# A mixture-of-experts router and its first expert: choice by tile, x split in two float32r parts on the side, lists and gates between units

## The chip, the core and the metric

The kernel runs on one core of a Trainium2 chip. The core has five engines that run their own instruction streams and wait for each other through semaphores: TensorE (matmul, PE in the rows; its weight loads are PEld), VectorE (DVE), ScalarE (ACT), GpSimd (POOL) and SyncE (SP, which issues the weight transfers here). The metric is the device time of one execution in microseconds, the median of several; the times below are positions in one profiled execution, counted from its start.

## What is computed

Three transformer blocks on 256 tokens of 1024 features, in float32: two layers of a hybrid mixer (the second with a mixture of experts) and a further block. What the change touches is the mixture of experts of the second layer:

```python
def moe_swiglu(x, w_router, w_gate, w_up, w_down):
    xt = x.reshape(B * S, D)                                  # 256 x 1024
    logits = (xt @ w_router).astype(jnp.float32)              # 256 x 8
    top_v, top_i = lax.top_k(logits, TOP_K)                   # 2 of 8 experts a token
    top_w = jax.nn.softmax(top_v, axis=-1)
    gates = jnp.sum(jax.nn.one_hot(top_i, N_EXPERTS) * top_w[..., None], axis=1)
    y = jnp.zeros((B * S, D), jnp.float32)
    for e in range(N_EXPERTS):
        y = y + gates[:, e:e + 1] * swiglu(xt, w_gate[e], w_up[e], w_down[e])
    return y
```

`swiglu` is `(silu(x @ w_gate) * (x @ w_up)) @ w_down` with a width of 3584.

## The kernel before

**Precision.** A float32 product is made of three float32r matmuls (`mm3`, lines 488 to 490): each operand is split in a high part (a float32r copy) and a low part (the difference). The weights come as chunks of 128x2048 through a ring of six buffers (`raw`, SyncE), ScalarE writes the high part into a ring of three slots (`whi`, line 1167), VectorE the low part (`wlo`, line 1559). A chunk's `raw` buffer is free after its low part, its slot after the matmuls that use it.

**The normalisation ahead of the router** (`layer_norm`, `ln_by_tile`) works on two tiles of 128 tokens. Each tile is transposed on TensorE (line 513), its high part `xth` copied by ScalarE (1203), its low part `xtl` subtracted by VectorE (1590). Between the tiles VectorE also splits the first expert's first chunk.

**The router** (its matmuls appear at lines 488 to 490 with 128x8 results): x is the stationary operand, the 8 columns of router weights move, so the logits come out with tokens in partitions. VectorE copies both tiles' logits (2040), compares each token's eight logits pairwise and counts (2047 to 2055): the two largest are chosen. Then, in one chain, each step waiting for the one before (`link`): the exponentials of ScalarE, their sum, the gates (2058 to 2063), the place of each token in its expert's list (2067, 2069) from five small matmuls with a triangle and with ones (1062 to 1066), and a flag that says whether an expert has more than 128 tokens (2070, 2071). All engines read that flag and branch. The branch taken here runs the experts on gathered rows, 128 a time.

**The first expert's rows** are gathered by TensorE: a one-hot matrix (1756) times x in full float32 (`gather_first`, 656), into two PSUM banks, one for each half of the features; ScalarE and VectorE write their high and low parts (`gathered`, 1278 and 1707). The other experts' rows go by GpSimd through a table in memory: four indirect transfers (445) that wait for the lists of rows (`rows_of_choices`, 1786 to 1801), and for each expert a load (431).

**An expert** is 14 units of 256 features. In a unit TensorE makes 24 gate and up matmuls, 12 down matmuls of the unit before, and turns the unit's product (693). ScalarE makes three high parts, the silu (1291) and the high part of the turned product (1297); VectorE three low parts, the product (1725) and the low part of the turned product (1731). The order of each engine is written out by hand in its own `unit` and `expert`; a unit's third low part stands between the product and the turned product's low part. The last expert's rows are put back by a matmul with a gated one-hot (1764), which TensorE transposes behind unit 0 of expert 0 (`turn_gates`, 700) and ScalarE copies (1308).

## Time and profile before

| | |
|---|---|
| median of 3 runs | 2162.11 us (2161.14 to 2162.51) |
| the profiled execution | 2161.23 us, span 2159.4 us |
| TensorE busy | 2044.5 us (95%) |
| VectorE busy | 1515.0 us (70%) |
| ScalarE busy | 1246.3 us (58%) |
| GpSimd busy | 73.5 us (3%) |
| last projection matmul before the router's normalisation starts | 479.13 |
| first expert matmul | 511.64 |

Busy shares are averages over stages with different limits. Read the stage that the change touches: an engine that waits has an idle time before its next instruction, and the row names what ended it. A matmul's duration in a row includes the time in which it runs down the pipeline; the distance between two starts is what a matmul costs in a row of them. PEclk is the granted clock of TensorE as a share of 2.4 GHz: 0.50 is 1.2 GHz.

### The profile page before, as it was taken

How to read it: one execution, taken by the hardware profiler on the slowest of the kernel's cores; microseconds unless marked ns; L12 is line 12 of the kernel's file. 1: busy time of each engine (PE TensorE's matmuls, PEld its weight loads, DVE VectorE, ACT ScalarE, POOL GpSimd, SP SyncE). 2: the span in 40 equal slices, each digit the busy share in tenths (PEclk: the TensorE clock that was granted, in tenths of full speed). 3: DMA queues.
4: the chain of work that ended last, by engine and by line, in shares of the span. 5: the costliest groups of instructions: out<-in, count | busy, mean ns of one | idle time of the engine just before them, and what ended most of it. 6: DMA issues, size and time to landing. Idle time of an engine off the chain costs nothing.

```text
span 2159.4 us, 26354 instructions
## 1 busy us (share of the span) xinstructions
PE 2044.5 (95%) x9606; PEld 1694.9 (78%) x9606; DVE 1515.0 (70%) x1528; ACT 1246.3 (58%) x1305; POOL 73.5 (3%) x84
## 2 busy tenths in 40 slices
PE   6989998988999999999999999997999988989997
PEld 6868887877888888888888888875888766877886
DVE  5675545776898899988988988996555644445553
ACT  5444344544777777777777777775343544434443
POOL 1010000001000000000000000410000000000000
PEclk9999999997999999999999999998999967999999
DMA  7347554236999999999999999994555322424550
GB/s 310 123 153 244 185 187 145 103 118 248 366 378 377 385 384 372 385 377 383 376 385 373 382 372 373 410 368 180 193 192 184 146 98 78 169 97 170 183 189 20
DMA packets 78375, 548.72 MB, mean 254 GB/s; under 512 B 8961, under 2 KB 8961, under 8 KB 15841
## 3 DMA queue, kind: packets, MB, share of 16 engines
q1 hardware_dynamic: 72576, 519.77, 63.8%
q0 software_dynamic: 5712, 27.77, 3.4%
q8 instruction: 58, 0.95, 0.2%
q14 instruction: 29, 0.23, 0.0%
HBM read 540.68 MB, written 10.49 MB: 255 GB/s over the span
## 4 chain that ended last, share of the span: by engine, by line
PE 90%; DVE 6%; ACT 2%; issue 1%; DMA 0%; POOL 0%; DVEq 0%; ACTq 0%; POOLq 0%
PE ps L488 28%; PE ps L490 27%; PE ps L489 27%; DVE wlo L1559 1%; PE ps L693 1%; PE ps L625 1%; PE ps L504 1%; DVE resid L1618 0%; ACT whi L1167 0%; PE ps L890 0%; PE ps L911 0%; DVE r L1614 0%; ACT xth L1185 0%; PE ps L777 0%; PE ps L918 0%
## 5 line engine op out<-in xcount | busy, mean ns | idle before, releaser
L1559 DVE TENSOR_TENSOR wlo<-raw,whi 128x2048 fp32r<-128x2048 f32 (+3 forms) x504 | 1140.6, 2266 | 341.0 <-ACT whi L1167 336.5
L1167 ACT ACTIVATE whi<-raw 128x2048 fp32r<-128x2048 f32 (+3 forms) x504 | 949.8, 1886 | 232.2 <-PE ps L490 229.7
L488 PE MATMUL ps<-whi,xth 128*128 128x512 f32 (+2 forms) x1872 | 747.9, 400 | 22.0 <-DVE xtl L1590 5.8
L490 PE MATMUL ps<-whi,xtl 128*128 128x512 f32 (+2 forms) x1872 | 728.6, 389 | 0.0
L489 PE MATMUL ps<-wlo,xth 128*128 128x512 f32 (+2 forms) x1872 | 727.1, 388 | 0.0
L488 PEld LDWEIGHTS ps<-whi,xth 128*128 128x128 f32 x1872 | 356.2, 190 | 94.4 <-issue 15.1
L490 PEld LDWEIGHTS ps<-whi,xtl 128*128 128x128 f32 x1872 | 355.8, 190 | 72.5
L489 PEld LDWEIGHTS ps<-wlo,xth 128*128 128x128 f32 x1872 | 356.9, 191 | 65.2
L488 PE MATMUL ps<-whi,hth 128*128 128x512 f32 (+2 forms) x736 | 287.5, 391 | 7.3 <-DVE htl L1685 4.5
L490 PE MATMUL ps<-whi,htl 128*128 128x512 f32 (+2 forms) x736 | 285.9, 388 | 0.0
L489 PE MATMUL ps<-wlo,hth 128*128 128x512 f32 (+2 forms) x736 | 285.2, 388 | 0.0
L488 PEld LDWEIGHTS ps<-whi,hth 128*128 128x128 f32 x736 | 138.5, 188 | 37.6 <-issue 6.9
L490 PEld LDWEIGHTS ps<-whi,htl 128*128 128x128 f32 x736 | 138.6, 188 | 28.4
L489 PEld LDWEIGHTS ps<-wlo,hth 128*128 128x128 f32 x736 | 138.6, 188 | 27.0
L1291 ACT ACTIVATE prob<-ps 128x256 f32<-128x256 f32 x112 | 43.0, 384 | 90.1 <-PE ps L490 90.1
L1297 ACT ACTIVATE hth<-ps 128x256 fp32r<-128x256 f32 x112 | 43.0, 384 | 84.6 <-PE ps L693 84.6
L1257 ACT ACTIVATE hth<-ps 128x512 fp32r<-128x512 f32 x33 | 19.7, 598 | 101.0 <-PE ps L625 101.0
L1252 ACT ACTIVATE prob<-ps,rstd 128x256 f32<-128x256 f32 x44 | 18.4, 470 | 79.4 <-PE ps L490 79.4
L1685 DVE TENSOR_TENSOR htl<-ps,hth 128x512 fp32r<-128x512 f32 x33 | 22.8, 691 | 52.4 <-ACT hth L1257 52.4
L1725 DVE TENSOR_TENSOR probt<-prob,ps 128x256 f32<-128x256 f32 x112 | 46.4, 414 | 2.8 <-ACT prob L1291 2.8
L1677 DVE SCALAR_TENSOR_TENSOR probt<-prob,rstd,ps 128x256 f32<-128x256 f32 x44 | 19.2, 477 | 41.6 <-ACT prob L1252 41.6
L1731 DVE TENSOR_TENSOR htl<-ps,hth 128x256 fp32r<-128x256 f32 x112 | 46.8, 418 | 0.0
(331 smaller groups left out, 1271.2 us busy)
## 6 DMA issues: line engine op xcount, KB each, us to landing
raw<-in_stream SPq DMA_DIRECT2D x481, 1024.0 KB, 6.9
raw<-in_stream SPq DMA_DIRECT2D x8, 768.0 KB, 4.8
bc<-in_rows POOLq DMA_DIRECT2D x5, 1024.0 KB, 5.1
slot_rows<-in_blank POOLq DMA_DIRECT2D x7, 512.0 KB, 9.2
kc<-slot_rows POOLq DMA_DIRECT2D x7, 512.0 KB, 8.4
sum_rows<-r POOLq DMA_DIRECT2D x7, 512.0 KB, 9.2
raw<-in_stream SPq DMA_DIRECT2D x4, 832.0 KB, 4.8
raw<-in_stream SPq DMA_DIRECT2D x4, 640.0 KB, 3.9
```

The source lines that it names most:

```text
L488: pe.matmul(o, ah, bh, start=start, stop=False, skip_group_check=True)
L489: pe.matmul(o, ah, bl, start=False, stop=False, skip_group_check=True)
L490: return pe.matmul(o, al, bh, start=False, stop=stop, skip_group_check=True)
L504: m = pe.transpose(ps[banks[k // 2]][:, (k % 2) * S + t * P:(k % 2) * S + (t + 1) * P], src[:, t, k * P:(k + 1) * P], ident)
L625: m = pe.transpose(ps[2][:, k * S + t * P:k * S + (t + 1) * P], hs[:, t, k * P:(k + 1) * P], ident)
L1167: act.activation(whi[:, c.split, 0:c.width], raw[:, c.raw, 0:c.width], ACT.Copy).then_inc(hi_done, 1)
L1291: act.activation(sg[:, 0, :], ps[0][:, 0:FU], ACT.Silu).then_inc(sem("e_sg"), 1)
L1297: act.activation(hth[:, 0:2, 0:P], ps[1][:, 0:2 * P].rearrange("p (k s) -> p k s", k=2), ACT.Copy).then_inc(sem("e_hh"), 1)
L1559: dve.tensor_tensor(wlo[:, c.split, 0:c.width], raw[:, c.raw, 0:c.width], f32(whi[:, c.split, 0:c.width]), ALU.subtract).then_inc(lo_done, 1)
L1685: dve.tensor_tensor(htl[:, 0:2, :], ps[2][:, :].rearrange("p (k s) -> p k s", k=2), f32(hth[:, 0:2, :]), ALU.subtract).then_inc(unit_sem(n ...
L1725: dve.tensor_tensor(hs[:, 0, :], sg[:, 0, :], ps[0][:, FU:2 * FU], ALU.mult).then_inc(sem("e_h"), 1)
L1731: dve.tensor_tensor(htl[:, 0:2, 0:P], ps[1][:, 0:2 * P].rearrange("p (k s) -> p k s", k=2), f32(hth[:, 0:2, 0:P]), ALU.subtract).then_inc( ...
```

## The change

The router's weights become the stationary operand and 128 tokens move, so the logits come out with the 8 experts in partitions; ScalarE copies them to SBUF, and one transpose for each tile brings them back. Tile 0's choice is made as soon as tile 1's x is written, tile 1's afterwards. The gates, the lists and the shares are taken out of the chain: the count of the flag comes first, the places inside the branch, the lists behind unit 1, the gates and the gated one-hot behind unit 5, the shares behind units 6 and 7, the way back behind unit 8. The transposes of the gated one-hot move from behind unit 0 to behind unit 5.

While the router runs, ScalarE writes the high part of x's rows into the slot that the router's chunk leaves, and GpSimd the low part. The one-hot is float32r now, and the first expert is gathered from both parts into four banks, which ScalarE alone copies.

```diff
@@ GpSimd, exchange_rows
                 pool.sem_inc(sem("y_kept"), 2)
+                for t in range(T):
+                    pool.wait_ge(sem("rt_halved"), t + 1)
+                    pool.tensor_tensor(row_lo[t], x[:, t, :], f32(row_hi[t]), ALU.subtract).then_inc(sem("rt_halves"), 1)
                 pool.wait_ge(sem("blank"), 16 * (NE - 1))
@@ TensorE, gather_first
-                    for k in range(4):
-                        for t in range(T):
-                            m = pe.matmul(ps[4 + g][:, k * P:(k + 1) * P], x[:, t, (4 * g + k) * P:(4 * g + k + 1) * P],
-                                          onehot[:, t, :], start=(t == 0), stop=(t == T - 1))
-                    m.then_inc(sem("e_ga"), 1)
+                    for rows, bank, signal in ((row_hi, 4, "e_first"), (row_lo, 6, "e_ga")):
+                        for k in range(4):
+                            for t in range(T):
+                                m = pe.matmul(ps[bank + g][:, k * P:(k + 1) * P],
+                                              rows[t][:, (4 * g + k) * P:(4 * g + k + 1) * P], onehot[:, t, :],
+                                              start=(t == 0), stop=(t == T - 1))
+                        m.then_inc(sem(signal), 1)
@@ TensorE, expert
                         turn(0)
-                        turn_gates()
                     else:
                         unit(e, q, 0, base, rounds, U_E * e)
                     unit(e, q, 1, base + 3, rounds, U_E * e + 1)
                     for lo_u, hi_u in ((2, 6), (6, 10), (10, U_E)):
                         if lo_u == 6:
+                            if isinstance(e, int) and e == 0:
+                                turn_gates()
@@ TensorE, router
-                            m = mm3(ps[4][:, t * NE:(t + 1) * NE], xth[:, k, t * P:(t + 1) * P],
-                                    xtl[:, k, t * P:(t + 1) * P], whi[:, c.split, k * NE:(k + 1) * NE],
-                                    wlo[:, c.split, k * NE:(k + 1) * NE], start=(k == 0), stop=(k == KD - 1))
-                    m.then_inc(used, 1)
+                            m = mm3(ps[4 + t][0:NE, 0:P], whi[:, c.split, k * NE:(k + 1) * NE],
+                                    wlo[:, c.split, k * NE:(k + 1) * NE], xth[:, k, t * P:(t + 1) * P],
+                                    xtl[:, k, t * P:(t + 1) * P], start=(k == 0), stop=(k == KD - 1))
+                        m.then_inc(used if t == T - 1 else sem("rt_first"), 1)
+                        pe.wait_ge(sem(f"rt_copied{t}"), 1)
+                        pe.transpose(ps[t][:, 0:NE], logits[:, t * P:(t + 1) * P], ident[0:NE, 0:NE]).then_inc(
+                            sem(f"rt_logits{t}"), 1)
@@ ScalarE, ln_by_tile (tile 0; the same for tile 1 behind the next chunk's high part)
+                if stage == "ln1_1":
+                    act.wait_ge(sem("rt_first"), 1)
+                    act.activation(logits[:, 0:P], ps[4][0:NE, 0:P], ACT.Copy).then_inc(sem("rt_copied0"), 1)
+                    act.wait_ge(*at(stage, "x", 1))
+                    act.activation(row_hi[0], x[:, 0, :], ACT.Copy).then_inc(sem("rt_halved"), 1)
                 split_tile(stage, 1)
@@ ScalarE, experts
-                    gathered(0, g, g + 1)
+                    for signal, done, dst, bank in (("e_first", "e_gh", xth, 4), ("e_ga", "e_gx", xtl, 6)):
+                        act.wait_ge(sem(signal), g + 1)
+                        act.activation(dst[:, 4 * g:4 * g + 4, 0:P], ps[bank + g][:, :].rearrange("p (k s) -> p k s", k=4),
+                                       ACT.Copy).then_inc(sem(done), 1)
@@ VectorE, new
+            def choose(t):
+                tri8 = const("tri8").rearrange("p (e f) -> p e f", e=NE)
+                dve.wait_ge(sem(f"rt_logits{t}"), 1)
+                link(dve.tensor_copy(lg[:, 0, t], ps[t][:, 0:NE]))
+                mine = lg[:, 0, t].unsqueeze(2).to_broadcast([P, NE, NE])
+                other = lg[:, 0, t].unsqueeze(1).to_broadcast([P, NE, NE])
+                dve.tensor_tensor(lg3[:, 0, t], other, mine, ALU.is_gt)
+                link(dve.tensor_tensor(lg3[:, 1, t], other, mine, ALU.is_equal))
+                link(dve.tensor_tensor(lg3[:, 1, t], lg3[:, 1, t], tri8, ALU.mult))
+                link(dve.tensor_tensor(lg3[:, 0, t], lg3[:, 0, t], lg3[:, 1, t], ALU.add))
+                link(dve.tensor_reduce(lg[:, 2, t], lg3[:, 0, t], AX, ALU.add))
+                return dve.tensor_scalar(lg[:, 3, t], lg[:, 2, t], 2.0, None, ALU.is_lt)
@@ VectorE, expert
                     unit(e, q, 1, base + 3, rounds, U_E * e + 1)
+                    if isinstance(e, int) and e == 0:
+                        rows_of_choices()
                     for lo_u, hi_u in ((2, 6), (6, 10), (10, U_E)):
                         if lo_u == 6:
+                            if isinstance(e, int) and e == 0:
+                                gates_of_choices()
+                                for t in range(T):
+                                    m = dve.tensor_scalar(gated[:, t], slots, lg[:, 6, t, NE - 1:NE], lg[:, 5, t, NE - 1:NE],
+                                                          ALU.is_equal, ALU.mult)
+                                m.then_inc(sem("rt_gated"), 1)
                             for j in range(lo_u, hi_u):
                                 unit(ahead, q, j, base + 3 * j, rounds, U_E * e + j)
+                                if e == 0 and j < lo_u + 2:
+                                    share_of_choice(j - lo_u)
+                                if e == 0 and j == lo_u + 2:
+                                    rows_back()
...
```

VectorE between the last split of x (`xtl`) and the choice (1590, 1559 and 2040 to 2055 before; `wlo` is the split of a weight chunk, `lg` the logits and choices, `qkt` the pairwise comparisons). Before:

```order
L1590 TENSOR_TENSOR xtl<-ps,xth 128x4x128 [waits xh] x2
L1559 TENSOR_TENSOR wlo<-raw,whi 128x2048 [waits hi_done]
L2040 COPY lg<-ps 128x16 [waits used]
L2041 TENSOR_REDUCE small<-lg 128x2 [waits dve_chain]
L2047 TENSOR_TENSOR qkt<-lg 128x64
L2048 TENSOR_TENSOR qkt<-lg 128x64
L2047 TENSOR_TENSOR qkt<-lg 128x64
L2048 TENSOR_TENSOR qkt<-lg 128x64
L2051 TENSOR_TENSOR qkt<-qkt,cst 128x64 [waits dve_chain]
```

And now, from the same place (1588 is the split of a weight chunk, 1626 to 1634 the choice of tile 1):

```order
L1619 TENSOR_TENSOR xtl<-ps,xth 128x4x128 [waits xh]
L1588 TENSOR_TENSOR wlo<-raw,whi 128x2048 [waits hi_done]
L1626 COPY lg<-ps 128x8 [waits rt_logits1]
L1629 TENSOR_TENSOR qkt<-lg 128x64 [waits dve_chain]
L1630 TENSOR_TENSOR qkt<-lg 128x64
L1631 TENSOR_TENSOR qkt<-qkt,cst 128x64 [waits dve_chain]
L1632 TENSOR_TENSOR qkt<-qkt 128x64 [waits dve_chain]
L1633 TENSOR_REDUCE lg<-qkt 128x8 [waits dve_chain]
L1634 TENSOR_SCALAR lg<-lg 128x8 [waits dve_chain]
```

The choice works on one tile there, the copy waits for the transposed logits, and the chunk split ahead of it is the first expert's first chunk, which stood between the tiles.

TensorE behind unit 5 of expert 0 (705 turns the unit's product, 755 is the end of a loop, 712 transposes the gated one-hot, 495 to 497 are the next unit). Now:

```order
L705 MATMUL ps<-cst,probt 128x128 [waits e_h]
L705 MATMUL ps<-cst,probt 128x128
L755 REGISTER_ALU
L755 COMPARE_AND_BRANCH
L712 MATMUL ps<-cst,h 128x128 [waits e_gx,rt_gated]
L712 MATMUL ps<-cst,h 128x128
L495 MATMUL ps<-whi,xth 128x512 [waits lo_done]
```

The two transposes that wait for `rt_gated` stood behind unit 0's turn and stand here now, ahead of unit 6's first matmul.

VectorE at the same place, behind unit 5 (1776 is the low part of the turned product, 1843 to 1847 the gates, 1796 the gated one-hot, 1588 the next unit's first chunk). Now:

```order
L1776 TENSOR_TENSOR htl<-ps,hth 128x2x128 [waits e_hh]
L1808 REGISTER_ALU
L1808 COMPARE_AND_BRANCH
L1843 TENSOR_TENSOR lg<-lg 128x16 [waits rt_exp]
L1844 TENSOR_REDUCE small<-lg 128x2 [waits dve_chain]
L1845 RECIPROCAL small<-small 128x2 [waits dve_chain]
L1847 TENSOR_SCALAR lg<-lg,small 128x8 [waits dve_chain]
L1847 TENSOR_SCALAR lg<-lg,small 128x8
L1796 TENSOR_SCALAR h<-h,lg 128x128 [waits dve_chain]
L1796 TENSOR_SCALAR h<-h,lg 128x128
```

The gates and the gated one-hot stood ahead of expert 0 and stand behind unit 5 here.

## Rows read from the trace of the kernel before

**Rows 1.** Stretches: us, busy by engine, granted clock, DMA share, GB/s

```profile
core 0: us, PE busy (x) PEld busy (x) DVE busy (x) ACT busy (x) POOL busy (x), PEclk, DMA share, GB/s
...
491.00:496.80 5.80, 5.28 (x24) 5.19 (x24) 3.41 (x4) 3.61 (x3) 0.00 (x0) 0.50 0.50 203
503.90:509.00 5.10, 5.10 (x24) 5.10 (x25) 3.40 (x19) 0.60 (x1) 0.95 (x1) 0.50 0.00 2
...
511.70:517.40 5.70, 5.68 (x24) 4.37 (x24) 2.69 (x3) 2.25 (x2) 1.53 (x2) 1.00 0.80 293
640.00:740.00 100.00, 100.00 (x455) 82.13 (x454) 90.05 (x64) 76.08 (x61) 1.07 (x2) 1.00 0.98 380
```

**Rows 2.** Order of time on TensorE: start, us, line, count, idle before and releaser

```profile
491.46 0.37 PE L488 MATMUL ps<-whi,xth 128*128 128x8 f32 x1 [0.56 <-DVE xtl L1590]
...
496.38 0.35 PE L490 MATMUL ps<-whi,xtl 128*128 128x8 f32 x1
499.00 0.59 PE L1062 MATMUL ps<-lg,h 128*128 128x8 f32 x2 [2.26 <-DVE lg L2055]
...
503.88 6.35 PE L656 MATMUL ps<-h,resid 128*128 128x128 f32 x32 [2.58 <-DVE h L1756]
511.64 0.50 PE L488 MATMUL ps<-whi,xth 128*128 128x512 f32 x1 [1.41 <-DVE xtl L1707]
...
521.98 0.50 PE L488 MATMUL ps<-whi,xth 128*128 128x512 f32 x1 [0.25 <-DVE wlo L1559]
```

**Rows 3.** Order of time on VectorE, router to first expert

```profile
493.36 2.29 DVE L1559 TENSOR_TENSOR wlo<-raw,whi 128x2048 fp32r<-128x2048 f32 x1 [1.11 <-ACT whi L1167]
496.78 0.17 DVE L2040 COPY lg<-ps 128x16 f32<-128x16 f32 x1 [1.12 <-PE ps L490]
...
498.77 0.17 DVE L2055 TENSOR_SCALAR lg<-lg 128x16 f32<-128x16 f32 x1
498.98 0.17 DVE L2058 TENSOR_TENSOR lg<-lg 128x16 f32<-128x16 f32 x1
...
499.59 0.23 DVE L2062 TENSOR_SCALAR lg<-lg,small 128x8 f32<-128x8 f32 x1
...
501.41 0.17 DVE L2067 SCALAR_TENSOR_TENSOR lg<-ps,lg 128x16 f32<-128x16 f32 x1 [0.87 <-PE ps L1066]
...
502.03 0.15 DVE L2071 TENSOR_SCALAR flag<-small 128x1 int32<-128x1 f32 x1
503.35 0.48 DVE L1756 TENSOR_SCALAR h<-h,lg 128x128 f32<-128x128 f32 x2 [1.16 <-issue]
...
511.50 0.60 DVE L1764 TENSOR_SCALAR h<-h,lg 128x128 f32<-128x128 f32 x2
```

**Rows 4.** Order of time on TensorE, a stretch at half clock, 256 columns

```profile
1881.84 0.42 PE L488 MATMUL ps<-xth,whi 128*128 128x256 f32 x1
1882.05 0.41 PE L489 MATMUL ps<-xtl,whi 128*128 128x256 f32 x1
```

**Rows 5.** Order of time on ScalarE

```profile
482.94 1.06 ACT L1215 ACTIVATE resid<-r 128x1024 f32<-128x1024 f32 x1
...
517.42 0.38 ACT L1291 ACTIVATE prob<-ps 128x256 f32<-128x256 f32 x1 [3.45 <-PE ps L490]
```

**Rows 6.** Order of time, GpSimd and VectorE beside each other near 1397

```profile
1396.26 2.58 POOL L461 TENSOR_TENSOR h<-h 128x1024 f32<-128x1024 f32 x1
...
1397.18 3.82 DVE L1559 TENSOR_TENSOR wlo<-raw,whi 128x2048 fp32r<-128x2048 f32 x1 [0.26 <-ACT whi L1167]
```

**Rows 7.** Order of time on GpSimd, its second transfer behind the normalisation

```profile
489.79 0.54 POOL L422 DMA_DIRECT2D h<-in_route  x1
```

**Rows 8.** Order of time, unit 5 of expert 0 into unit 6

```profile
561.43 0.48 PE L488 MATMUL ps<-whi,xth 128*128 128x512 f32 x1
...
563.20 0.42 DVE L1731 TENSOR_TENSOR htl<-ps,hth 128x256 fp32r<-128x256 f32 x1
```

**Rows 9.** Stretches around an idle time of TensorE, columns as in rows 1

```profile
1878.40:1880.50 2.10, 0.06 (x2) 0.06 (x1) 1.16 (x3) 2.04 (x6) 0.00 (x0) 1.00 0.73 293
...
1881.30:1884.60 3.30, 3.30 (x18) 3.30 (x17) 2.65 (x6) 2.47 (x3) 0.00 (x0) 0.51 0.03 12
```

More of the change, by code:

```diff
@@ L318, in program @@
         first_row, stays = route[:, 3, 0:NE], route[:, 3, NE:2 * NE]
-        onehot = hflat[:, a + 4 * P:a + 6 * P].rearrange("p (t s) -> p t s", t=T)
+        onehot = hth[:, 2, :].rearrange("p (t s) -> p t s", t=T)
+        row_slot = AT["router"] % SPLIT
+        row_hi, row_lo = ([w[:, row_slot, D * (1 - t):D * (2 - t)] for t in range(T)] for w in (whi, wlo))
         gated = hflat[:, a + 6 * P:a + 8 * P].rearrange("p (t s) -> p t s", t=T)
@@ L322, in program @@
         xs = kc[:, :, :, :].rearrange("p t h d -> p (t h d)")[:, 0:D]
+        logits = qkt[0:NE, 0, S:2 * S]
         gexp = qkt[:, 0, 0:U_MOE].rearrange("p (n t) -> p n t", t=T)
@@ L1449, in _ @@
                     advance(AT["router"] + LEAD)
+                    act.wait_ge(used, AT["router"] + 1)
+                    act.activation(logits[:, P:S], ps[5][0:NE, 0:P], ACT.Copy).then_inc(sem("rt_copied1"), 1)
+                    act.wait_ge(*at("ln1_1", "x", T))
+                    act.activation(row_hi[1], x[:, 1, :], ACT.Copy).then_inc(sem("rt_halved"), 1)
                     act.wait_ge(sem("rt_max"), 1)
@@ L1619, in layer_norm @@
                                              op0=ALU.mult, op1=ALU.add).then_inc(sem("x"), 1)
+                if stage == "ln1_1":
+                    link(choose(0))
                 if stage in BY_TILE:
@@ L1759, in experts @@
                 advance(first_chunk + LEAD - 1)
-                rows_of_choices()
-                for g in range(2):
-                    gathered(0, g, g + 1)
-                for t in range(T):
-                    m = dve.tensor_scalar(gated[:, t], slots, lg[:, 6, t, NE - 1:NE], lg[:, 5, t, NE - 1:NE],
-                                          ALU.is_equal, ALU.mult)
-                m.then_inc(sem("rt_gated"), 1)
                 expert(0, 0, 0)
@@ L1779, in experts, with places_of_choices, gates_of_choices, ends_of_choices @@
                             sem("resid"), 1)
+            def places_of_choices():
+                dve.wait_ge(sem("rt_rank"), 1)
+                link(dve.scalar_tensor_tensor(out=lg[:, 6], in0=ps[4][:, 32:48].rearrange("p (t e) -> p t e", t=T), scalar=1.0,
+                                              in1=lg[:, 3], op0=ALU.add, op1=ALU.mult))
+                dve.tensor_scalar(lg[:, 6], lg[:, 6], -1.0, None, ALU.add).then_inc(sem("rt_placed"), 1)
+                dve.wait_ge(sem("rt_placed"), 1)
+            def gates_of_choices():
+                dve.wait_ge(sem("rt_exp"), T)
+                link(dve.tensor_tensor(lg[:, 4], lg[:, 1], lg[:, 3], ALU.mult))
+                link(dve.tensor_reduce(small[:, 1, 0:T], lg[:, 4], AX, ALU.add))
+                link(dve.reciprocal(small[:, 2, 0:T], small[:, 1, 0:T]))
+                for t in range(T):
+                    m = dve.tensor_scalar(lg[:, 5, t], lg[:, 4, t], small[:, 2, t:t + 1], None, ALU.mult)
+                link(m)
+            def ends_of_choices():
+                return small[:, 7, 0:2 * T].rearrange("p (t c) -> p t c", c=2)
             def rows_of_choices():
-                row1, later, both = lg[:, 2], small[:, 5, 0:T], small[:, 6, 0:T]
-                ends = small[:, 7, 0:2 * T].rearrange("p (t c) -> p t c", c=2)
+                row1, later, both, ends = lg[:, 2], small[:, 5, 0:T], small[:, 6, 0:T], ends_of_choices()
                 link(dve.tensor_tensor(row1, lg[:, 6], first_row.unsqueeze(1).to_broadcast([P, T, NE]), ALU.add))
@@ L2072, in _ @@
-                    dve.sem_inc(sem("rt_flag"), 1)
+                    dve.wait_ge(sem("rt_count"), 1)
+                    link(dve.tensor_reduce(small[:, 4, 0:1], ps[5][:, 0:NE], AX, ALU.max))
+                    dve.tensor_scalar(flag[:, :], small[:, 4, 0:1], float(P), None, ALU.is_gt).then_inc(sem("rt_flag"), 1)
+                    dve.wait_ge(sem("rt_flag"), 1)
                     overfull = dve.value_load(flag[0:1, 0:1], min_val=0, max_val=1)
```

90 lines of the change are left out of this document (40 added, 50 removed).

## The prediction

> **What bounds the kernel now.** I read the granted clock and busy time by stretch first, then each engine's order of time around the router, then the same for one unit deep in the expert stage. In the expert stage TensorE is busy 100.00 us of 100 at a granted clock of 1.00 [rows 1]: nothing makes it wait there, so a microsecond by which the first expert starts earlier is a microsecond at the end, and a microsecond for which TensorE is held inside that stage is one too. Between the router and the first expert TensorE is what waits. Its last router matmul starts at 496.38, the five rank matmuls begin at 499.00, the gather at 503.88 and the first expert matmul at 511.64 [rows 2]. What lies between is one chain on VectorE: copy of the logits at 496.78, choice done at 498.77 + 0.17 = 498.94, gates from 498.98 on, rank taken up at 501.41, flag at 502.03, then a branch of about 1.2 us to the one-hot at 503.35 [rows 3]. TensorE's clock is 0.50 from the router to the gather [rows 1].
>
> **The change part by part.** All times are positions in the profiled execution, whose own time is 2161.23 us (span 2159.4); the median shown is 2162.11, 0.9 above.
>
> *Router.* Now 24 matmuls of the second tile stand 0.214 us apart (491.46 to 496.38, 23 steps) and the last ends at 496.73 [rows 2]. Afterwards the weights (8 columns) are loaded and 128 columns of x move. No row shows 128 moving columns of this type. Bounds: 256 moving columns stand 0.213 apart at half clock [rows 4], half of that is 0.107; the present pace of 0.214 if the load still sets it; and 0.40, what a matmul of 128 columns in full precision costs in the present gather (6.35 for 16 matmuls of two records [rows 2]). I take 0.107, because the row of 256 columns stands nearest and the 8-column matmuls here are one record each, not several. So 491.46 + 24 x 0.107 + 0.25 = 494.3. Then two steps are new on the path: a ScalarE copy of the logits (0.38, the row of 256 columns [rows 5]) and one transpose on TensorE with its hand-overs (0.35 of a small record [rows 2] and 0.1). Logits in reach at 495.2 instead of 496.78.
>
> The present pace is the same for the load and for the matmul, so the row doesn't say which of the two sets it. The Trainium skill (TensorE: Matmul & The Clock Gate, LDWEIGHTS) lets the load's time follow the columns of the stationary operand: by it the 8-column load vanishes and the sum stands; by a load that costs what it does now, the sum is the third rival's. No run here shows an 8-column load.
>
> *Choice.* One tile instead of two, the other tile's being done before: seven linked steps of about 0.2, 1.5 us against 2.16 (496.78 to 498.94 [rows 3]). VectorE's split of the first expert's first chunk (2.29 [rows 3]) now stands right before it and ends at about 495.2, just in time. Undisturbed, the choice would be done at 496.7, 2.25 earlier than now.
>
> *The low part of x on GpSimd.* Two subtracts of 128x1024 with two SBUF inputs, 2.58 us each by the row of GpSimd's add [rows 6]. That row prices a collision too: the VectorE subtract that starts at 1397.18 under it takes 3.82 instead of 2.29 and so ends 2.3 us after GpSimd does (1396.26 + 2.58 = 1398.84): it stood until GpSimd was done [rows 6]. The first part begins after the two DMA issues that end at 490.33 [rows 7] and delays VectorE's chunk split (free at 492.25, 1.11 before 493.36 [rows 3]) by 0.6; this is in the 495.2 above. The second needs ScalarE's high part of tile 1, which follows the logits copy (494.7) by a 128x1024 copy of 1.06 [rows 5]: GpSimd starts at 495.9 and holds until 498.5. The choice's last two-input step, the addition, is due at 496.0. GpSimd is first by 0.1 us, so I take the collision: addition at 498.5, choice done at 499.2, 0.25 later than now. If the addition wins, it is 2.25 earlier than now; both ends stay in the range.
>
> Rows 6 show this for a large VectorE operation alone. The Trainium skill (SBUF — State Buffer, Who interferes with whom) says that any VectorE instruction with two SBUF inputs waits for the whole of a GpSimd instruction that reads SBUF, which would hold the 64-element addition just as long; without that rule the sum would be 2.5 lower.
>
> *From the choice to the gather.* Now 498.94 to 503.88, 4.94 us. Afterwards the count's two matmuls (4 records) come first: now ten records take 499.00 to 501.41, 2.41; six fewer at 0.215 leave 1.12. Flag 0.35 (two steps, as around 502.03), branch 1.2 (502.18 to 503.35), then inside the branch the places (two steps, 0.42; their rank matmuls are done by then) and the one-hot 0.53: 3.65, a gain of 1.3. Gates (from 498.98 on) and lists (behind the one-hot) leave the path.
>
> *Gather and hand-over.* 32 records before (16 matmuls in full precision), 503.88 to 510.23, 0.198 each; 32 after, 0.107 to 0.213 by clock [rows 4]: -0.3 to +0.45, I take 0. After it TensorE now waits 1.41 us for VectorE's low part [rows 2]. The high and low parts now come as two ScalarE copies, those of the first half are done while the second half is gathered, and those of the second are needed only 12 matmuls into the first unit, half of the 5.7 us that its 24 take [rows 1]: -1.35. The clock stood at 0.50 for the first 5 us of the present gather and at 1.00 in the first unit [rows 1]; if the new gather doesn't raise it, the first unit starts at half clock, up to 1.7 more. I take nothing and keep it for the range.
>
> *Turning the gates.* Moved from behind unit 0 to behind unit 5 on TensorE; on VectorE the gates are now computed behind its own unit 5. VectorE's unit ends late: TensorE goes straight on from the turn to the next unit at 561.43, while VectorE writes that unit's low part only at 563.20 [rows 8]. Only then come the gates (three links, 498.98 to 499.59, and two more instructions, 0.4) and the gated one-hot (0.60 [rows 3]). So TensorE, which executes in order, stands from 561.43 to 563.55 + 1.0 + 0.6 + 0.05 = 565.2, and the two transposes that it then makes cost 0.3 before the next unit: **+4.07**. Behind it nothing else suffers: ScalarE waits there too, but the chunks of the next gate and up matmuls are split already, and their 24 matmuls, 5.7 us [rows 1], cover the next split. The place it left, unit 0, wins nothing, since TensorE waits there for a chunk's split anyway (0.25 at 521.98 [rows 2]). A gap of 2.1 us elsewhere in this trace was followed, at 1881.3, by 3.3 us at 0.51 [rows 9]; after nearly four idle microseconds I take the same: 3.3 us at half speed cost **+1.65**. Bounds 0 and 3.
>
> *Lists and shares between units.* 1.2 us on VectorE behind unit 1, 0.85 behind units 6 and 7, 0.6 behind 8, against about 0.85 us of idle time per unit there (90.05 busy of 100 [rows 1]): +0.2.
>
> **Sum.** +0.25 - 1.3 + 0 - 1.35 + 4.07 + 1.65 + 0.2 = +3.5 on 2161.23, 2164.7; against the median 2165.6. This is +0.16%; what a measurement of this kernel can tell from no change is about 0.2%, 4.3 us, so the forecast is no change, leaning to slower. The routing gives about 2.4 us and the wait at unit 5 takes 5.7.
>
> **Rivals.**
> 1. *The collision with GpSimd misses.* The choice ends at 496.7, the sum is +1.0: 2163.1. For it: GpSimd is ahead by 0.1 us alone in my reckoning. Against: any delay of the choice lets GpSimd go first.
> 2. *The narrow matmul costs what one of full precision does* (0.40). Both tiles' router matmuls then last up to 24 x 0.40 = 9.6 us, tile 1 begins only after tile 0, and ScalarE's high part of tile 0, which waits for tile 0's logits, stands ahead of tile 1's split. Tile 0's would end some 5 us later than now, tile 1's at about 505 instead of 496.7; the gather would take up to 32 x 0.40 = 12.8. With the clock risen in part: +7 to +20, about 2174, slower. It decides from 0.25 us a matmul on. For it: no row excludes it. Against: the one-record 8-column matmuls.
> 3. *The weight load keeps the pace at 0.214.* Router done at 496.73 as now, the copy and the transpose (0.9) on top, collision included: 2.5 above the forecast, 2168.1, slower by 0.28%.
> 4. *The wait at unit 5 doesn't come about*, because VectorE is ahead there. Then -2.25 - 1.3 - 1.35 + 0.2 = -4.7: 2157.4, faster. Against it: VectorE's unit ends 1.8 us after TensorE has gone on [rows 8], since its last split follows ScalarE, which follows TensorE.
>
> **How the numbers follow.** Forecast 0.43, rivals 0.25, 0.12, 0.12, 0.08. Of the forecast a third lies above 4.3 us, through the clock in the first unit: 0.14 slower, 0.29 same. Rival 1 is same but for 0.01. Rival 2 is slower. Rival 3: 0.09 slower, 0.03 same. Rival 4: 0.07 faster, 0.01 same. So faster 0.07, same 0.57, slower 0.36. The range reaches down to rival 1 with the clock kept up after the gap (2160) and up to the near part of rival 2 (2173). The likeliest case alone spans 2163 to 2168.
>
> **What would show it.** In the profile after: router matmuls 0.107 apart or not; a step of the choice beside GpSimd's second subtract that stands about 2.5 us; a wait of about 1.1 us from the choice to the count; no wait between gather and first expert matmul; and, about 50 us into the experts, one wait of TensorE of about 4 us on the gated one-hot, with a half-clock stretch behind it. If that wait is under 1 us, the forecast is wrong; if the router's matmuls stand over 0.25 apart, rival 2 holds.

## The result and the profile after

The changed kernel takes 2167.11 us (median of 20 runs, 2165.04 to 2170.43) against 2162.1 us before (20 runs): ratio 1.0023, interval 1.0016 to 1.0030, 5.0 us slower. The forecast was 2165.6, 3.5 slower.

One execution of each was profiled (after: span 2164.8). Their starts can't be compared directly: the last projection matmul ahead of the router starts at 479.13 before and at 481.95 after, and over the fourteen profiles of this case that start lies between 478.8 and 482.0, although next to nothing was changed ahead of it. TensorE's clock falls and rises at other moments there: in the three profiles with a start above 481.9 it ran at 0.50 for 17.1 us ahead of it, in the other eleven for 13.7. So positions below are counted from that matmul: a start in the profile minus 479.13, 481.95 and so on.

| us after the last projection matmul | second tile's router | ranks (choice done) | gather | first expert matmul | unit 1 | unit 5 | unit 6 | unit 8 | median |
|---|---|---|---|---|---|---|---|---|---|
| before | 12.33 | 19.87 | 24.75 | 32.51 | 39.60 | 73.88 | 82.30 | 99.62 | 2162.1 |
| after | 14.30 | 21.31 | 24.74 | 31.62 | 40.85 | 75.63 | 88.06 | 106.94 | 2167.1 |

The first expert starts 0.89 sooner, the first unit is 2.14 longer, unit 5 to unit 6 takes 12.43 instead of 8.42, and the unit behind that 1.54 more. TensorE in order of time, after (start, us, line, count, idle before and what released it):

```profile
496.25 0.28 PE L495 MATMUL ps<-xth,whi 128*8 128x128 f32 x1 [2.64 <-DVE xtl L1619]
...
498.67 0.31 PE L497 MATMUL ps<-xth,wlo 128*8 128x128 f32 x1
499.34 0.27 PE L1068 MATMUL ps<-cst,qkt 8*128 8x8 f32 x1 [0.36 <-ACT qkt L1476]
503.26 0.59 PE L1078 MATMUL ps<-lg,h 128*128 128x8 f32 x2 [3.66 <-DVE lg L1634]
...
506.69 1.97 PE L664 MATMUL ps<-hth,whi 128*128 128x128 f32 x8 [1.12 <-DVE hth L1814]
...
513.57 0.73 PE L495 MATMUL ps<-whi,xth 128*128 128x512 f32 x1
...
565.86 0.38 PE L705 MATMUL ps<-cst,probt 128*128 128x128 f32 x2
569.76 0.59 PE L712 MATMUL ps<-cst,h 128*128 128x128 f32 x2 [3.52 <-DVE h L1796]
570.01 0.77 PE L495 MATMUL ps<-whi,xth 128*128 128x512 f32 x1
```

These answer to [rows 2] and [rows 8]. The second tile's 24 router matmuls are now 0.107 apart (2.42 over 23 steps, of which the first is 0.07) and the wait between gather and first expert is gone, but the second tile's router waits 2.64 for its x where it waited 0.56, the ranks wait 3.66, and at unit 5 TensorE stands 3.52 for the gated one-hot. VectorE of the same kernel, answering to [rows 3]:

```profile
492.61 0.22 DVE L1633 TENSOR_REDUCE lg<-qkt 128x8 f32<-128x64 f32 x1
492.87 2.60 DVE L1634 TENSOR_SCALAR lg<-lg 128x8 f32<-128x8 f32 x1
495.50 1.29 DVE L1619 TENSOR_TENSOR xtl<-ps,xth 128x512 fp32r<-128x512 f32 x2
...
499.65 0.17 DVE L1626 COPY lg<-ps 128x8 f32<-128x8 f32 x1 [0.65 <-PE ps L1068]
...
500.25 0.23 DVE L1631 TENSOR_TENSOR qkt<-qkt,cst 128x64 f32<-128x64 f32 x1
500.50 2.25 DVE L1632 TENSOR_TENSOR qkt<-qkt 128x64 f32<-128x64 f32 x1
...
503.04 0.17 DVE L1634 TENSOR_SCALAR lg<-lg 128x8 f32<-128x8 f32 x1
...
567.76 0.42 DVE L1776 TENSOR_TENSOR htl<-ps,hth 128x256 fp32r<-128x256 f32 x1
568.10 0.17 DVE L1843 TENSOR_TENSOR lg<-lg 128x16 f32<-128x16 f32 x1
...
569.11 0.60 DVE L1796 TENSOR_SCALAR h<-h,lg 128x128 f32<-128x128 f32 x2
```

And GpSimd's two subtracts:

```profile
493.07 2.36 POOL L446 TENSOR_TENSOR wlo<-resid,whi 128x1024 fp32r<-128x1024 f32 x1
500.31 2.36 POOL L446 TENSOR_TENSOR wlo<-resid,whi 128x1024 fp32r<-128x1024 f32 x1 [4.88 <-ACT whi L1478]
```

One step of each choice, 0.17 and 0.22 long elsewhere, ends just when a GpSimd subtract ends: 492.87 + 2.60 = 495.47 against 493.07 + 2.36 = 495.43, and 502.75 against 502.67. These are the two collisions meant below. The first holds up the second tile's x, since VectorE splits it only behind the first tile's choice; the second holds up the ranks. The granted clock by stretch, after (columns as in rows 1):

```profile
506.70:513.50 6.80, 6.80 (x32) 6.80 (x33) 2.13 (x1) 1.79 (x3) 0.00 (x0) 0.50 0.41 155
513.60:518.40 4.80, 4.80 (x13) 3.74 (x13) 2.16 (x1) 3.68 (x3) 0.00 (x0) 0.50 0.00 0
518.80:521.40 2.60, 2.60 (x13) 2.03 (x11) 0.00 (x0) 0.00 (x0) 0.00 (x0) 1.00 0.55 164
566.00:569.70 3.70, 0.24 (x3) 0.00 (x1) 3.56 (x9) 0.38 (x1) 0.00 (x0) 1.00 1.02 423
570.10:573.10 3.00, 3.00 (x9) 2.36 (x8) 0.49 (x1) 2.18 (x2) 0.00 (x0) 0.50 1.02 426
```

Before, the clock rose within the gather, at about 509.0, and the first unit ran at 1.00 [rows 1]. Now the whole gather and 4.8 us of the first unit run at 0.50, though TensorE never stands in them.

### The profile page after: what moved, and what is told of

Same layout as the page of the kernel before. It is cut to its first block, busy times and chain, and to the rows that moved or that the text cites. A ratio compares the mean times of both kernels' runs of the same rounds, so it can differ in the third digit from the quotient of the medians.

```text
span 2164.8 us, 26367 instructions
## 1 busy us (share of the span) xinstructions
PE 2045.7 (94%) x9608; PEld 1693.3 (78%) x9608; DVE 1518.3 (70%) x1528; ACT 1250.8 (58%) x1311; POOL 81.3 (4%) x86
## 4 chain that ended last, share of the span: by engine, by line
PE 90%; DVE 6%; ACT 2%; issue 1%; DMA 1%; POOL 0%; DVEq 0%; SPq 0%; ACTq 0%; POOLq 0%
PE ps L495 28%; PE ps L497 27%; PE ps L496 27%; DVE wlo L1588 1%; PE ps L705 1%; PE ps L632 1%; ACT whi L1183 1%; PE ps L511 0%; PE ps L903 0%; ACT xth L1201 0%; PE ps L924 0%; DVE resid L1661 0%; DMA raw<-in_stream 0%; PE ps L664 0%; PE ps L931 0%
## 5 line engine op out<-in xcount | busy, mean ns | idle before, releaser
L495 PE MATMUL ps<-xth,whi 128*128 128x256 f32 (+1 forms) x144 | 40.3, 282 | 7.7 <-DVE xtl L1608 4.0
```

The costliest lines, as they stand in the source:

```text
L495: pe.matmul(o, ah, bh, start=start, stop=False, skip_group_check=True)
```

## The experiments

The theory after the result had three parts: the wait at unit 5 with its half-clock stretch (5.5 us), GpSimd's collisions with the two choices (4.4), and a first unit at half clock (2.1). Each ratio below is to the kernel before as timed beside that version (medians of 2161.8 to 2162.8 us). A difference in us is one of medians, and the intervals leave 1.5 to 3.5 us either way on each version.

**Gates ahead of expert 0.** VectorE computes them where it stood idle for 7.4 us; TensorE's two transposes stay behind unit 5.

```diff
@@ VectorE, experts
                 advance(first_chunk + LEAD - 1)
+                gates_of_choices()
+                for t in range(T):
+                    m = dve.tensor_scalar(gated[:, t], slots, ...)
+                m.then_inc(sem("rt_gated"), 1)
                 expert(0, 0, 0)
@@ VectorE, expert: the same lines taken out ahead of unit 6
```

> VectorE computes the gates and the gated one-hot ahead of expert 0, behind the split of the second weight chunk, where it stands idle for 7.4 us in the changed kernel; TensorE still turns them behind unit 5. Theory (the wait at unit 5 is 4.0 us and the half clock behind it 1.7): TensorE goes straight on at unit 5, no half-clock stretch there, 5.7 us less than the changed kernel, about 2161.4. Rival (the clock's later half-speed stretches fall otherwise, as they gave back 5 us between 1800 and 1960 of the changed kernel's profile, so that a gain here is lost there): the wait is gone, but the time falls by under 1.5 us.

Measured: 2162.74 us (ratio to before 0.9998, 0.9989 to 1.0007), 4.4 less than the changed kernel. TensorE at unit 5:

```profile
565.93 0.38 PE L705 MATMUL ps<-cst,probt 128*128 128x128 f32 x2
566.15 0.38 PE L712 MATMUL ps<-cst,h 128*128 128x128 f32 x2
566.29 0.48 PE L495 MATMUL ps<-whi,xth 128*128 128x512 f32 x1
```

The 3.52 of waiting and the half clock behind are gone; unit 8 starts 101.64 after the last projection matmul instead of 106.94, 5.3 sooner. The theory holds, the rival does not. GpSimd's two subtracts are still there, and the same two steps of VectorE take 2.60 and 2.25 again.

**Low part on VectorE.** Behind the one-hot, in halves; the gather's high part doesn't wait for it.

```diff
@@ GpSimd, exchange_rows
-                for t in range(T):
-                    pool.wait_ge(sem("rt_halved"), t + 1)
-                    pool.tensor_tensor(row_lo[t], x[:, t, :], f32(row_hi[t]), ALU.subtract)...
@@ VectorE, experts, behind rt_one
+                for g in range(2):
+                    cut = slice(512 * g, 512 * g + 512)
+                    for t in range(T):
+                        dve.tensor_tensor(row_lo[t][:, cut], x[:, t, cut], f32(row_hi[t][:, cut]), ALU.subtract)...
```

> The low part of x's rows is subtracted by VectorE behind the one-hot, in halves, instead of by GpSimd while the router runs. Theory (VectorE's steps of 2.60 and 2.25 us in the two choices stood because GpSimd's subtract ran): both steps take 0.17 to 0.22 us, the second tile's x is split 2.4 us sooner, the choice ends 4.4 us sooner; TensorE waits under 0.8 us for the low parts inside the gather; 3.6 to 4.4 us less than the changed kernel, about 2163. Rival (the steps stood for another reason, such as ScalarE's copies or the transfers): they stay long and 2.6 us of work are added, no gain or slower.

Measured: 2162.55 us (1.0003, 0.9994 to 1.0012), 4.6 less than the changed kernel. The addition and the low parts on VectorE:

```profile
496.08 0.22 DVE L1631 TENSOR_TENSOR qkt<-qkt 128x64 f32<-128x64 f32 x1
...
500.10 2.49 DVE L1819 TENSOR_TENSOR wlo<-resid,whi 128x512 fp32r<-128x512 f32 x4
```

The step takes 0.22, the first tile's 0.18, the ranks start at 16.86 instead of 21.31 (4.45 sooner), and the 2.49 of work that VectorE took over make TensorE wait nowhere in the gather. ScalarE's copies are still there, so the rival is out. Some 0.4 of the 4.45 came of the clock, which was at 1.00 for 3.4 us ahead of the second tile's router in this profile; with both edits, where it was not, the ranks start 4.0 sooner (17.29).

**GpSimd's subtract in eighths.** Sixteen instructions of 128x128 on GpSimd instead of two.

```diff
-                    pool.tensor_tensor(row_lo[t], x[:, t, :], f32(row_hi[t]), ALU.subtract)...
+                    for n in range(8):
+                        cut = slice(128 * n, 128 * n + 128)
+                        m = pool.tensor_tensor(row_lo[t][:, cut], x[:, t, cut], f32(row_hi[t][:, cut]), ALU.subtract)
```

> The changed kernel with each of GpSimd's two subtracts of 128x1024 cut into eight of 128x128; nothing else. Theory (a VectorE step that comes while a GpSimd subtract runs stands until that one instruction ends): the steps of 2.60 and 2.25 us fall below 0.6 us, though several may be hit, the choice ends 2.5 to 4 us sooner, 2163 to 2164.5. Rival (VectorE stands until GpSimd has nothing more to do, or the eight follow each other too closely for VectorE to come in between): one step in each choice still takes over 2 us, 2167 as before the cut.

Measured: 2166.34 us (1.0022, 1.0012 to 1.0032): as the changed kernel. VectorE in the two choices, and GpSimd's sixteen in one row (shortest, median and longest in ns, first and last start):

```profile
490.12 0.18 DVE L1637 TENSOR_SCALAR lg<-lg 128x8 f32<-128x8 f32 x1
...
492.14 3.27 DVE L1591 TENSOR_TENSOR wlo<-raw,whi 128x2048 fp32r<-128x2048 f32 x1
...
495.53 3.57 DVE L1632 TENSOR_TENSOR qkt<-lg 128x64 f32<-128x64 f32 x1
```

```profile
L448 POOL TENSOR_TENSOR wlo<-resid,whi x16: 442/444/2490, 490.3 to 498.6; 128x128 fp32r<-128x128 f32 x16
```

The first choice came through, and the second tile's router starts 2.0 sooner than in the changed kernel (12.30 against 14.30). VectorE's chunk split behind it got in ahead of the last of the first eight, at the price of about 1.0 (3.27 instead of 2.28), and that eighth took 2.49 in turn. But a step of 0.22 in the second choice then took 3.57 while GpSimd ran the other eighths of 0.44 one behind the other (the last starts at 498.6), so the ranks come only 0.25 sooner (21.06). Smaller instructions didn't let the short step in between; the rival holds there. Only taking the work off GpSimd freed both choices.

**Both edits.**

> Both edits: gates ahead of expert 0, low part on VectorE. Theory: the two gains add, 9.3 to 10.1 us less than the changed kernel, about 2157, 5 us less than the kernel before. Rival (the first unit's start is worth less than it looks, since the clock rises only some time after the gather has begun, or the later stretches take it back): the gains don't add, 2160 or more.

Measured: 2158.07 us (0.9984, 0.9975 to 0.9993), 9.0 less than the changed kernel: 4.4 and 4.6 add up within what the intervals leave (by the ratios 5.4 and 4.3, together 8.4). The rival's 2160 or more isn't there.

**The gather in full float32**, with the gates ahead of expert 0, as the kernel before gathers.

```diff
@@ TensorE, gather_first
-                    for rows, bank, signal in ((row_hi, 4, "e_first"), (row_lo, 6, "e_ga")):
-                        ...
+                    for k in range(4):
+                        for t in range(T):
+                            m = pe.matmul(ps[4 + g][:, k * P:(k + 1) * P], x[:, t, (4 * g + k) * P:(4 * g + k + 1) * P],
+                                          onehot[:, t, :], start=(t == 0), stop=(t == T - 1))
```

> Gates ahead of expert 0, and the first expert gathered from x itself with a one-hot in full float32, high and low part taken from it by ScalarE and VectorE, as in the kernel before; no float32r parts of x's rows, so nothing on GpSimd. Theory (the gather in full precision has TensorE at full clock before the first unit, the one of float32r parts leaves it at half clock for 11.5 us and into the first unit): the clock rises during the gather, the first unit runs at full clock, 2.6 us less there, against 1.4 us less of wait and hand-over with the parts: about 1 us less than the version with both edits, 2156. Rival (the clock rises a certain time after the wait, whichever gather runs): first unit at half clock as well, 1.4 us more than the version with both edits, 2158.5.

Measured: 2155.24 us (0.9972, 0.9962 to 0.9983), 2.8 less than the version with parts. Its gather, and its clock in the gather and in the first unit:

```profile
499.54 6.60 PE L660 MATMUL ps<-h,resid 128*128 128x128 f32 x32 [1.12 <-DVE h L1796]
```

```profile
499.60:505.00 5.40, 5.40 (x25) 5.40 (x26) 2.78 (x2) 0.60 (x1) 0.00 (x0) 0.50 0.33 111
507.60:513.00 5.40, 5.40 (x24) 4.38 (x24) 3.50 (x7) 2.26 (x2) 0.00 (x0) 1.00 0.18 27
```

The clock rises before the gather ends, and the first unit is at full clock: it lasts from 28.72 to 35.60, that of the version with parts from 27.59 to 35.54. This isn't one profile's chance: in all four profiles with the gather in full and no idle matmuls the clock rises within the gather, 3.9 to 5.8 us behind its start; in all five with parts it rises only in the first unit, 8.9 to 12.1 us behind the gather's start. What the parts save in the hand-over (1.13 here) the first unit loses, and at unit 8 the two profiles are level (96.37, 96.28); by the medians the parts are the slower, with intervals that overlap. The theory's 1 us is within that; the rival's loss is not there.

**Idle matmuls.** 37 matmuls of ident by ident (the identity matrix in full float32), result unused, on TensorE where it would wait, with the parts and with the gather in full.

```diff
+            def warm(n, bank=0):
+                for i in range(n):
+                    pe.matmul(ps[bank][:, P:2 * P], ident, ident, start=True, stop=True)
@@ TensorE, router
+                    warm(6)
...
                         turn_tile("ln1_1", t)
+                        warm(3, bank=t)
...
+                        warm((4, 1)[t], bank=t)
                         pe.wait_ge(sem(f"rt_copied{t}"), 1)
...
+                        warm((10, 6)[t], bank=1 - t)
...
```

> The version with both edits (gates ahead of expert 0, low part on VectorE), and 37 idle matmuls of ident by ident (128x128, full float32, result unused) on TensorE where it would wait: ahead of and behind the turns of x, around the turned logits, behind the ranks and ahead of the gather. Theory (the half clock from the second tile to the first unit comes of TensorE's waits): the clock stays at 1.00 through router, gather and first unit; turns 0.9, router 1.1, count 0.4, gather 3.4 and first unit 1.5 us shorter: 7 us less than without, about 2151. Rival (the clock falls for all that, or the idle matmuls stand in the way at half clock): same or up to 3 us slower.

> The version with the gather in full float32, and the same 37 idle matmuls. Theory: clock at 1.00 throughout; turns, router, count and gather shorter by 0.9, 1.1, 0.4 and 3.0 us, first unit as before: 5 us less than without, about 2150; against the version with parts and idle matmuls it keeps the 1.4 us of wait between gather and first expert, so it is the slower of the two by about 1 us. Rival: the clock falls for all that, same or up to 3 us slower than without.

> The version with float32r parts, gates ahead of expert 0, low part on VectorE and 37 idle matmuls once more, for a second profile, since its times lie 13 us apart. Theory (the gather from float32r parts is what lowers the clock, though TensorE never stands in it): the clock is 1.00 up to the gather and 0.50 from within the gather on or in the first unit. Rival (the fall in the first profile came of the 0.45 us waits ahead of the gather): the clock stays at 1.00, and so does it in every second run.

Measured: with parts 2155.96 us (0.9965, 0.9952 to 0.9979; single runs from 2148.0 to 2161.2), once more 2158.56 in a single run; with the gather in full 2153.22 (0.9964, 0.9950 to 0.9978). By the medians that is 2.1 and 2.0 less than without, where 7 and 5 were expected, and the intervals overlap with those of the versions without; in the profiles unit 8 starts 1.1 and 4.4 sooner. Up to the gather, gather, first unit: with parts (first and second profile), then in full:

```profile
490.00:501.00 11.00, 9.49 (x86) 8.44 (x85) 8.86 (x27) 5.88 (x8) 1.16 (x2) 1.00 0.58 214
501.20:501.60 0.40, 0.40 (x4) 0.40 (x5) 0.40 (x1) 0.00 (x0) 0.00 (x0) 1.00 0.00 0
501.80:502.50 0.70, 0.70 (x6) 0.70 (x5) 0.70 (x2) 0.00 (x0) 0.00 (x0) 0.50 0.03 12
502.50:507.50 5.00, 5.00 (x25) 5.00 (x25) 4.59 (x10) 1.79 (x3) 0.00 (x0) 0.50 0.06 10
507.60:511.00 3.40, 3.40 (x9) 2.73 (x9) 0.76 (x1) 3.17 (x3) 0.00 (x0) 0.50 0.66 275
```

```profile
489.00:499.40 10.40, 8.91 (x81) 7.79 (x79) 8.33 (x26) 5.87 (x8) 1.16 (x2) 1.00 0.62 227
500.70:506.00 5.30, 5.30 (x27) 5.30 (x27) 4.72 (x10) 1.79 (x3) 0.00 (x0) 0.50 0.16 25
506.00:509.50 3.50, 3.50 (x10) 2.73 (x10) 0.97 (x1) 3.38 (x3) 0.00 (x0) 0.50 0.62 262
```

```profile
489.00:499.90 10.90, 9.37 (x85) 8.25 (x83) 8.80 (x27) 4.93 (x7) 1.16 (x2) 1.00 0.60 216
499.90:503.70 3.80, 3.79 (x33) 3.65 (x32) 2.88 (x2) 0.60 (x1) 0.00 (x0) 1.00 0.15 24
505.20:511.00 5.80, 5.74 (x24) 4.43 (x24) 3.53 (x8) 2.33 (x3) 0.00 (x0) 1.00 0.39 112
```

The idle matmuls keep the clock at 1.00 through both tiles' routers in all three. With the gather in full it stays there and the gather takes 3.84 instead of 6.60. With parts it falls in both profiles, as the second run's theory had it, 0.5 to 0.6 us after the gather has begun (501.15 and 499.48), without a gap on TensorE in the gather. A wait of 0.45 lies about 1 us ahead of the gather, but the version with the gather in full has it too (0.47) and keeps its clock, so the wait by itself doesn't lower it. Why so little of the other gather should do so isn't shown.

The expected order of the two is turned round in these profiles: full, not parts, is the shorter to unit 8 (92.0 against 95.2). That it is so in every run isn't shown. The twelve runs of the version with parts lie 13 us apart, and their mean granted clock goes with the time: 0.977 or 0.978 in the five of 2148.0 to 2153.3 us, 0.972 to 0.974 in the seven of 2154.8 to 2161.2. Both profiles are of the second kind (0.974), so the clock may well stay up in the gather of the others; a mean over the run doesn't say where it fell.

**Idle matmuls in float32r**, two for each one, with the gather in full.

```diff
-                for i in range(n):
-                    pe.matmul(ps[bank][:, P:2 * P], ident, ident, start=True, stop=True)
+                for i in range(2 * n):
+                    pe.matmul(ps[bank][:, P:2 * P], hth[:, 2, 0:P], hth[:, 2, 0:P], start=True, stop=True)
```

> The version with the gather in full float32 and idle matmuls, but each idle matmul replaced by two of float32r (128 columns of a float32r copy of ident against itself), so that TensorE is as busy as with those in full precision. Theory (float32r matmuls of 128 columns don't keep the clock up, full-precision ones do): the clock falls to 0.50 between the two tiles or at the second tile's router as without idle matmuls; 2 to 5 us slower than with full-precision ones, 2155 to 2158. Rival (what counts is that TensorE is busy): the clock stays at 1.00 to the first unit, about 2153.

Measured: 2153.97 us (4 runs; 0.9957, 0.9941 to 0.9972), not to be told from the other kind. The clock:

```profile
488.00:496.00 8.00, 6.74 (x67) 6.16 (x66) 7.46 (x19) 4.54 (x6) 1.16 (x2) 1.00 0.50 172
497.30:499.00 1.70, 1.48 (x8) 1.30 (x8) 1.16 (x5) 0.00 (x0) 0.00 (x0) 0.50 0.74 304
499.10:503.50 4.40, 4.40 (x22) 4.40 (x23) 1.79 (x2) 0.60 (x1) 0.00 (x0) 0.50 0.29 104
```

Neither expectation came out whole. The clock outlasts the second tile's router, against the theory, and falls ahead of the gather, against the rival; the gather then takes 5.97. That it does so in every run isn't shown: two of the four took 2151.5 and 2152.5 at a mean granted clock of 0.977, the other two, with the profiled one, 2155.4 and 2155.7 at 0.975.

**The first unit waits for each half of the gathered rows**, with the gather in full, with and without idle matmuls.

```diff
-                pe.wait_ge(sem("e_gx"), 2)
...
-                        gate_up(q, Chunk(first_chunk), Chunk(first_chunk + 1))
+                        gate_up(q, Chunk(first_chunk), Chunk(first_chunk + 1), first=True)
```

> The version with the gather in full float32 and the 37 idle matmuls; in addition the first unit waits for each half of the gathered rows by itself (as the changed kernel does) instead of for both. Theory (the 1.41 us between gather and first expert matmul are the hand-over of the second half alone, and its 12 matmuls come 2.8 us later): no wait between gather and first expert over 0.2 us, 1.2 to 1.4 us less than without, about 2151.8. Rival (ScalarE and VectorE give the second half too late for its matmuls): the wait moves to the middle of the first unit, no gain.

> The version with the gather in full float32 without idle matmuls, the first unit waiting for each half by itself. Theory (hand-over of the second half, as above): 1.2 to 1.4 us less than without, about 2154. Rival (a first unit that starts right behind the gather starts at half clock): no gain.

Measured: 2150.36 us with idle matmuls (5 runs; 0.9946, 0.9932 to 0.9959), 2153.83 without (5 runs; 0.9962, 0.9949 to 0.9976). Gather and first unit of the first:

```profile
498.07 3.84 PE L665 MATMUL ps<-h,resid 128*128 128x128 f32 x32
501.66 0.48 PE L492 MATMUL ps<-whi,xth 128*128 128x512 f32 x1
```

No wait is left between them; unit 8 starts at 90.29 (92.0 without the edit) and at 94.67 (96.37). The 1.7 of both pairs is what the theory said, a little more, and both rivals are out by the profiles; by the medians it is 2.9 and 1.4, with intervals that overlap. With idle matmuls, at 2150.4, this is the version with the lowest median, 0.54% under the kernel before and 0.77% under the changed one.

**The router's old operands**, in the version with the gather in full: x stationary, 8 columns move, no copy, no transposes.

```diff
-                            m = mm3(ps[4 + t][0:NE, 0:P], whi[...], wlo[...], xth[...], xtl[...], ...)
+                            m = mm3(ps[4 + t][:, 0:NE], xth[...], xtl[...], whi[...], wlo[...], ...)
```

> The version with the gather in full float32, with the router's operands as in the kernel before (x stationary, 8 columns move, logits read by VectorE from the bank), no copy and no transposes; choice still tile by tile. Theory (the second tile's router at half clock takes 5.3 us that way and 2.7 the other, and copy, transpose and hand-overs cost 1.0): 1.6 us slower than with the swapped router, about 2156.8. Rival (the first tile's router, which is longer too, delays the second tile): over 3 us slower.

Measured: 2157.14 us (0.9977, 0.9968 to 0.9986) against 2155.24. The second tile's first and last router matmul, and the ranks:

```profile
491.31 0.38 PE L492 MATMUL ps<-whi,xth 128*128 128x8 f32 x1 [0.63 <-DVE xtl L1601]
...
496.23 0.35 PE L494 MATMUL ps<-whi,xtl 128*128 128x8 f32 x1
498.22 0.59 PE L1070 MATMUL ps<-lg,h 128*128 128x8 f32 x2 [1.64 <-DVE lg L1616]
```

The second tile's router takes 4.92 from its first start to its last, as before, and the ranks start at 19.21 instead of 17.29. The swap is worth 1.9 there, where 1.6 was expected of the whole, but only 1.0 at the first expert matmul (28.72 against 29.71), since the clock rises 3.9 us into the gather here and 5.8 there, and 0.9 at unit 8 (96.37 against 97.31). The medians differ by 1.9 and the ratios by 0.0005 (1.1 us), and the intervals overlap almost wholly, so the times don't show the whole. The first tile's router delays nothing: the second tile's begins at 12.30, and at 12.31 with the swap.

The versions side by side, positions as in the first table:

| version | ranks | gather | first expert matmul | unit 8 | ratio to before |
|---|---|---|---|---|---|
| before | 19.87 | 24.75 | 32.51 | 99.62 | 1 |
| changed | 21.31 | 24.74 | 31.62 | 106.94 | 1.0023 |
| gates early | 21.32 | 24.74 | 31.63 | 101.64 | 0.9998 |
| low part on VectorE | 16.86 | 20.28 | 27.16 | 101.50 | 1.0003 |
| both | 17.29 | 20.71 | 27.59 | 96.28 | 0.9984 |
| gates early, gather in full | 17.29 | 20.71 | 28.72 | 96.37 | 0.9972 |
| the same, idle matmuls, halves | 16.12 | 19.13 | 22.72 | 90.29 | 0.9946 |

## Why the prediction was right where it was

Point by point, term as forecast and as measured (differences of the table's columns):

- *Router*: 0.107 a matmul forecast, 0.107 measured; rivals 2 and 3 (0.40, 0.214) are out. The Trainium skill's rule that a load takes the time of its stationary columns (TensorE: Matmul & The Clock Gate, LDWEIGHTS) agrees with it: the load of 8 columns doesn't keep the pace at 0.214.
- *Choice done*: +0.25 forecast, +1.44 measured. This is one of the two terms that were mis-sized. The collision with the second tile's choice came as reckoned: the addition took 2.25, some 2.0 too long. The one with the first tile's was missed: the prediction had GpSimd's first subtract delay a chunk split by 0.6, while VectorE, behind the write of x, makes the first tile's choice before it splits the second tile's x. The step beside GpSimd took 2.60 and the second tile's router began 1.97 later than before. Taking the work off GpSimd brought back 4.0 to 4.5.
- The Trainium skill (SBUF — State Buffer, Who interferes with whom) has the VectorE instruction wait for the GpSimd instruction that came first. The second tile's addition agrees with that, for it started 0.20 behind GpSimd's subtract. The first tile's step doesn't, for by the profile it started 0.20 ahead. Nor does the length of a wait go by one instruction: 3.57 beside eighths of 0.44.
- *Choice to gather*: -1.3 forecast, 3.43 against 4.88, -1.45.
- *Gather and hand-over*: -1.35 forecast, 6.88 against 7.76, -0.88; the gather at 0.213 a matmul is the upper end of the bound that was given (+0.45).
- *First unit*: 0 taken, "up to 1.7" kept for the range, +2.14 measured. This is the other mis-sized term, and the larger one. The gather from parts didn't raise the clock, as the prediction had allowed for without counting it.
- *Unit 5*: +4.07 forecast, +4.01 measured; *half clock behind it*: +1.65 forecast, +1.54. Both hung on one reading, that VectorE ends a unit after TensorE has gone on to the next; rival 4 is out.
- *Lists and shares*: +0.2 forecast, about +0.5 (34.78 against 34.28 from unit 1 to unit 5).
- *Slips in the working*, none of which moves the sum: in [rows 6] VectorE ends 2.16 after GpSimd, not 2.3; 32 matmuls at 0.107 are 3.4 us, so the gather's lower bound is -2.9 and not -0.3, unless the clock rises only as late as before; rival 4's -4.7 takes in that the collision misses too, with the collision it is -2.2.

The terms as measured sum to +7.3 at unit 8; the medians differ by 5.0. The other 2.3 aren't assigned: from unit 8 to the end the two profiles take 1580.65 and 1575.9 us, and that stretch lies between 1574.5 and 1581.2 in the fourteen profiles, so one profile of each doesn't say. The stage thus came out 3.8 above its forecast (choice 1.2, first unit 2.1, the rest 0.5) and the time only 1.5. The mechanism was right in the router, behind the choice and at unit 5; that the total came nearer than its terms is luck, since it takes the 2.3 that no term explains.

## What to carry to other kernels

When work moves to a later place in an engine's order, look at which engine reaches that place last: here VectorE ended unit 5 2.2 us after TensorE had gone on (568.18 against 565.97), so a result that it makes behind its own unit came late, and the same 1.6 us of work cost nothing where it stood idle. Work put on GpSimd beside short linked steps of VectorE can stop one of them until GpSimd is done (2.60, 2.25 and 3.57 here); put it on VectorE in a gap instead. And before a wait behind a gather is taken away by another kind of matmul, read the granted clock behind it: the 1.13 that the parts saved in the hand-over went in a first unit at 0.50.

## What the hardware showed that was not expected

A VectorE instruction of 128x8 with one input (492.87) took 2.60 beside GpSimd's subtract of 128x1024, although it started 0.20 ahead of it by the profile; so it did with the gates early, while with the subtract in eighths, or without it, the same instruction took 0.18. A short VectorE step stood through a row of GpSimd instructions of 0.44 (3.57), so breaking up GpSimd's work gave next to nothing. Without idle matmuls the clock rose within every gather in full float32 (four profiles, 3.9 to 5.8 us behind its start) and within none of float32r matmuls on 128 columns (five profiles). Behind the same idle matmuls it fell from 1.00 to 0.50 just after the start of the float32r gather in both profiles taken, with TensorE busy without a gap behind that start; the gather in full kept 1.00, and its first expert matmul came 5.25 behind its start, against 6.43 (501.15 to 507.58). The mean clocks of the single runs suggest that the fall doesn't come in each.
